# Spreading a decoder layer's late convolutions and transposes, reordering its last normalisation, and splitting the last gated block into halves

### What does this kernel compute?

```python
D_MODEL, BATCH, SEQ = 1024, 8, 2048   # conv and retention 512 wide each, 4 heads of 128
def _short_conv_mixer(cg, xin, bg, conv_w):
    u = cg * xin
    up = jnp.pad(u, ((0, 0), (CONV_K - 1, 0), (0, 0)))
    s = u.shape[1]
    return bg * (conv_w[0] * up[:, 0:s] + conv_w[1] * up[:, 1:s + 1] + conv_w[2] * up[:, 2:s + 2])
...
for layer in range(DEPTH):
    mod = silu(c) @ ada_w[layer] + ada_b[layer]
    shift_m, scale_m, gate_m, shift_f, scale_f, gate_f = jnp.split(mod, 6, axis=-1)
    h = x * (1.0 + scale_m) + shift_m
    mix = _hybrid_mixer(h, w_in[layer], conv_w[layer], w_out[layer])
    x = _layernorm(DN_ALPHA * x + gate_m * mix, ln1_g[layer], ln1_b[layer])
    h = x * (1.0 + scale_f) + shift_f
    ff = (silu(h @ w_gate[layer]) * (h @ w_up[layer])) @ w_down[layer]
    x = _layernorm(DN_ALPHA * x + gate_f * ff, ln2_g[layer], ln2_b[layer])
```

### What was edited?

The late convolutions (12 to 15) are laid out part by part over tiles 8 to 11, two of them interleaved. Of tiles 15 to 17, the output halves stand singly among the transposes, and one more output tile (11) is moved there from the feed-forward block. In the last normalisation the centred product of a tile follows directly behind its statistics, where it stood behind the next tile's down product, and the scaling on ScalarE (and the bias on GpSimd) moves forward by one tile with it. The gate and up products of the last 512 tokens in the last group are made as two passes of 256 tokens over the same 7 weight slices; the down products of tiles 12 and 13 stand in the second pass, those of 14 and 15 behind it. The diff, cut:

```diff
         F[n] = [[c[0]], [], [c[1]] + ada(n - 1), [c[2]]]
-    F[8] = [x(3, 0, 2), x(3, 2, 4), x(3, 4, 6) + ada(7), x(3, 6, 8)]
-    for n, i in ((9, 12), (11, 15)):
-        c = conv(i)
-        F[n] = [[c[0]], [], [c[1]], [c[2]]]
-    c, d = conv(13), conv(14)
-    F[10] = [[c[0]], [c[1]], [c[2], d[0]], [d[1], d[2]]]
+    F[7][3] += x(3, 0, 2)
+    F[8] = [x(3, 2, 4), x(3, 4, 6), x(3, 6, 8) + ada(7), [("c1", 12)]]
+    F[9] = [[("c2", 12)], [("c1", 13)], [("c3", 12)], [("c2", 13)]]
+    F[10] = [[("c1", 14)], [("c3", 13)], [("c2", 14)], [("c1", 15)]]
+    F[11] = [[("c3", 14)], [], [("c2", 15)], [("c3", 15)]]
     for n in (12, 13, 14):
         a, b = out(2 * n - 24), out(2 * n - 23)
         F[n] = [[a[0]], [a[1]], [b[0]], [b[1]]]
     a, b = out(6), out(7)
-    F[15] = [h2(0, 0, 2), h2(0, 2, 3), [a[0]] + h2(0, 3, 4) + [a[1]], h2(0, 4, 5) + [b[0]] + h2(0, 5, 6) + [b[1]]]
-    a, b = out(8), out(9)
-    F[16] = [[a[0]], [a[1]] + h2(0, 6, 8), [b[0], b[1]] + h2(1, 0, 2), h2(1, 2, 4)]
-    F[17] = [h2(1, 4, 5), h2(1, 5, 8), out(10), []]
+    F[15] = [h2(0, 0, 2), h2(0, 2, 4), [a[0]], [a[1]] + h2(0, 4, 5) + [b[0]] + h2(0, 5, 6) + [b[1]]]
+    a, b, c, d = out(8), out(9), out(10), out(11)
+    F[16] = [[a[0]], h2(0, 6, 7) + [a[1]] + h2(0, 7, 8), [b[0]], [b[1]] + h2(1, 0, 1)]
+    F[17] = [h2(1, 1, 2) + [c[0]] + h2(1, 2, 3), [c[1]] + h2(1, 3, 5), h2(1, 5, 6) + [d[0]] + h2(1, 6, 8) + [d[1]], []]
...
-        P.append(("gu", k, len(loads) - 1 if li is None else li, gi, fi, b))
+        P.append(("gu", k, len(loads) - 1 if li is None else li, gi, fi, b, 0))
...
         P.append(("aff", fi))
-        P.append(("out", 11 + fi))
-    extra = {3: [("out", 14), ("h2", 2, 0)], 4: [("out", 15), ("h2", 2, 1)], 5: [("h2", 2, 2), ("h2", 2, 3), ("norm", 15)],
+        P.append(("out", 12 + fi))
+    extra = {3: [("out", 15), ("h2", 2, 0)], 4: [("h2", 2, 1), ("h2", 2, 2)], 5: [("h2", 2, 3), ("norm", 15)],
...
-    for fi in range(7):
-        P.append(("gu", k, len(loads) - 7 + fi, 2, fi, 3))
-        k += 1
-        if fi % 2 == 0:
-            P.append(("dn", 2, 8 + fi // 2))
-    P.extend(("dn", 2, n) for n in range(12, 16))
+    for part in (1, 2):
+        for fi in range(7):
+            P.append(("gu", k, len(loads) - 7 + fi, 2, fi, 3, part))
+            k += 1
+            if part == 1 and fi % 2 == 0:
+                P.append(("dn", 2, 8 + fi // 2))
+            if part == 2 and fi in (2, 5):
+                P.append(("dn", 2, 12 + fi // 3))
+    P.extend(("dn", 2, n) for n in range(14, 16))
     return P, loads
+
+
+PART = {0: slice(0, 512), 1: slice(0, 256), 2: slice(256, 512)}
...
+        a_done = {(gi, b, t): max(k for k in range(len(GU)) if GU[k][1] == gi and GU[k][3] == b and PART[GU[k][4]].start <= 128 * t) + 1
+                  for gi in range(3) for b in range(4) for t in range(4)}
...
-                        ins = e.matmul(ps[pb + gu], lhsT=wgu[w][:, gu, kc, :], rhs=h2T[b][:, kc, :], start=(kc == 0), stop=(kc == 7))
+                        ins = e.matmul(ps[pb + gu][:, 0:ncol], lhsT=wgu[w][:, gu, kc, :], rhs=h2T[b][:, kc, cs],
+                                       start=(kc == 0), stop=(kc == 7))
...
-                e.wait_ge(s["dve_a"], a_done[gi, tb])
+                e.wait_ge(s["dve_a"], a_done[gi, tb, t])
...
                     e.wait_ge(s["dve_a"], k - 3)
-                e.activation(out=sgate[k % 4], in_=ps[2 * (k % 2)], func=AF.Silu).then_inc(s["act_si"], 1)
+                cs = PART[GU[k][4]]
+                ncol = cs.stop - cs.start
+                e.activation(out=sgate[k % 4][:, 0:ncol], in_=ps[2 * (k % 2)][:, 0:ncol], func=AF.Silu).then_inc(s["act_si"], 1)
...
             qk_evac(NT - 1)
+            fill(FILL[16][1][0])
             x1_norm(6)
-            for it in FILL[16][0] + FILL[16][1]:
-                fill(it)
+            fill(FILL[16][1][2])
             y_evac(NT - 2)
             x1_norm(7)
+            norm_heads(NT - 1)
             silu(0)
-            norm_heads(NT - 1)
-            for it in FILL[16][2]:
+            for it in FILL[16][3]:
                 fill(it)
             x1_norm(8)
             silu(1)
-            for it in FILL[16][3]:
-                fill(it)
+            for it in FILL[17][0]:
+                fill(it)
+            x1_norm(9)
             y_evac(NT - 1)
-            for it in FILL[17][0]:
-                fill(it)
-            x1_norm(9)
+            for it in FILL[17][1]:
+                fill(it)
             silu(2)
-            for it in FILL[17][1] + FILL[17][2]:
+            x1_norm(10)
+            for it in FILL[17][2]:
                 fill(it)
...
-                elif p[0] == "dn" and p[1] == 2 and 1 <= p[2] < NT - 1:
-                    x2_norm(p[2] - 1)
+                elif p[0] == "dn" and p[1] == 2 and p[2] < NT - 2:
+                    x2_norm(p[2])
...
                 for it in before_S:
-                    fill(it)
+                    if it[0] != "c2":
+                        fill(it)
                 mask(n - 1)
                 e.wait_ge(s["pe_T"], n)
                 if n > 1:
...
                 e.tensor_tensor(out=U32, in0=ps[6].rearrange("p (h i) -> p h i", h=4), in1=U32, op=ALU.add).then_inc(s["dve_u32a"], 1)
                 if n >= 13:
                     shift_row1(2 * n - 25)
-                for it in before_qk:
+                for it in [i for i in before_S if i[0] == "c2"] + before_qk:
                     gated([it])
                     fill(it)
...
+                e.tensor_tensor(out=aT[:, b, fi, cs], in0=ps[2 * (k % 2) + 1][:, 0:ncol], in1=sgate[k % 4][:, 0:ncol],
+                                op=ALU.mult).then_inc(s["dve_a"], 1)
...
-            def finish_x2(n):
-
+            def center_half(n, half):
+                hs = slice(half * 512, (half + 1) * 512)
                 e.wait_ge(s["dve_mv2"], n + 1)
+                e.wait_ge(d_out[n % 4], 16 * (n // 4))
+                e.scalar_tensor_tensor(out=xn3[n % 4][:, hs], in0=R[n][:, hs], scalar=l2[n % 2]["mv"][:, 0:1], in1=lng[:, hs],
+                                       op0=ALU.subtract, op1=ALU.mult).then_inc(s["dve_lng2"], 1)
+
+            def finish_half(n, half):
+                hs = slice(half * 512, (half + 1) * 512)
+                xh = xn3[n % 4][:, hs]
                 e.wait_ge(s["pl_rstd2"], n + 1)
-                e.wait_ge(d_out[n % 4], 16 * (n // 4))
-                for half in range(2):
-                    hs = slice(half * 512, (half + 1) * 512)
-                    xh = xn3[n % 4][:, hs]
-                    e.scalar_tensor_tensor(out=xh, in0=R[n][:, hs], scalar=l2[n % 2]["mv"][:, 0:1], in1=lng[:, hs], op0=ALU.subtract,
-                                           op1=ALU.mult).then_inc(s["dve_lng2"], 1)
-                    e.wait_ge(s["dve_lng2"], NT - 2 + 2 * (n - NT + 2) + half + 1)
-                    e.scalar_tensor_tensor(out=xh, in0=xh, scalar=l2[n % 2]["rstd"][:, 0:1], in1=lnb[:, hs],
-                                           op0=ALU.mult, op1=ALU.add).then_inc(s["dve_last"], 1)
+                e.wait_ge(s["dve_lng2"], n + 1 if n < NT - 1 else NT + half)
+                e.scalar_tensor_tensor(out=xh, in0=xh, scalar=l2[n % 2]["rstd"][:, 0:1], in1=lnb[:, hs],
+                                       op0=ALU.mult, op1=ALU.add).then_inc(s["dve_last"], 1)
 
             for p in P[3:]:
                 if p[0] == "gu":
...
                     n = p[2]
                     down_add(p[1], n, pair(p))
                     if p[1] == 2:
-                        if 1 <= n < NT - 1:
-                            center_x2(n - 1)
                         e.wait_ge(s["dve_dn"], 2 * NT * 2 + 2 * n + 2)
                         if n >= 2:
                             e.wait_ge(s["pl_ve2"], n - 1)
                         stats(R[n], l2[n % 2], s["dve_bn2"], s["dve_mv2"], n)
-            finish_x2(NT - 2)
-            finish_x2(NT - 1)
+                        if n < NT - 1:
+                            center_x2(n)
+            center_half(NT - 1, 0)
+            center_half(NT - 1, 1)
+            for n in (NT - 2, NT - 1):
+                for half in range(2):
+                    finish_half(n, half)
...
-                    if 2 <= n:
-                        affine_x2(n - 2)
                     rstd_row(n, l2[n % 2], s["dve_mv2"], s["pl_ve2"], s["pl_rstd2"], s["act_x2"])
+                    if 1 <= n < NT - 1:
+                        affine_x2(n - 1)
```

More of the change, by code:

```diff
@@ L328, in build @@
         load_first = [min(k for k in range(len(GU)) if GU[k][0] == i) for i in range(len(LOADS))]
-        a_done = {(gi, b): max(k for k in range(len(GU)) if GU[k][1] == gi and GU[k][3] == b) + 1 for gi in range(3) for b in range(4)}
+        a_done = {(gi, b, t): max(k for k in range(len(GU)) if GU[k][1] == gi and GU[k][3] == b and PART[GU[k][4]].start <= 128 * t) + 1
+                  for gi in range(3) for b in range(4) for t in range(4)}
         def wslot(li):
@@ L586, in gate_up @@
             def gate_up(k):
```

(59 more changed lines are left out.)

### What does the profiler show before the change?

The page is one execution under the profiler, slowest core; times in us unless marked ns, Lnnn a source line. Parts: engine busy times, 40 slices in busy tenths (PEclk is TensorE's granted clock), DMA queues, the critical chain, the costliest instruction groups (busy, mean ns, idle before and its releaser), DMA issues.

```text
span 868.5 us, 12638 instructions; the slowest of 8 cores (864.0 to 868.5 us)
## 1 busy us (share of the span) xinstructions
PE 781.8 (90%) x4168; PEld 385.4 (44%) x4248; DVE 452.1 (52%) x740; ACT 220.2 (25%) x384; POOL 313.9 (36%) x333
## 2 busy tenths in 40 slices
PE   0388999999989998899999999999999999999982
PEld 0334445445445444544554444444444444444440
DVE  0046455766466773557558854321124422279778
ACT  1021354435522453622541100011110011112221
POOL 4002235763734573222336610123320036455434
PEclk9689999999999999999999999999999999999995
DMA  8999998762202390248869940146362039782213
GB/s 172 177 155 210 206 187 165 127 97 51 68 25 74 97 146 26 74 75 120 121 75 149 153 62 1 30 92 97 54 94 24 1 62 151 80 101 95 97 49 121
DMA packets 108958, 85.96 MB, mean 99 GB/s; under 512 B 79712, under 2 KB 95328, under 8 KB 108896
## 3 DMA queue, kind: packets, MB, share of 16 engines
q0 software_dynamic: 94640, 39.33, 40.9%
q1 hardware_dynamic: 14256, 45.83, 15.8%
HBM read 116.08 MB, written 8.39 MB: 143 GB/s over the span
## 4 chain that ended last, share of the span: by engine, by line
PE 78%; DVE 8%; issue 5%; DMA 5%; POOL 2%; ACT 1%; DVEq 0%; another core or an unknown queue 0%; POOLq 0%; ACTq 0%
PE ps L598 34%; PE ps L624 16%; PE ps L358 8%; PE ps L367 6%; DMA arena<-w_in 5%; PE ps L437 5%; PE ps L375 3%; PE ps L444 1%; PE ps L352 1%; DVE arena L972 1%; DVE arena L857 1%; DVE arena L900 1%; PE ps L461 1%; DVE arena L889 1%; DVE arena L888 1%
## 5 line engine op out<-in xcount | busy, mean ns | idle before, releaser
L598 PE MATMUL ps<-arena 128*128 128x512 bf16 x1378 | 305.9, 379 | 2.1 <-ACT arena L704 0.5
L598 PEld LDWEIGHTS ps<-arena 128*128 128x128 bf16 x1408 | 137.7, 98 | 164.8 <-issue 0.5
L624 PE MATMUL ps<-arena 128*128 128x512 bf16 x691 | 155.2, 382 | 2.8 <-DVE arena L1055 2.1
L1017 DVE TENSOR_TENSOR arena<-ps,arena 128x512 bf16<-128x512 f32 x88 | 60.5, 690 | 170.2 <-PE ps L598 158.1
L777 ACT ACTIVATE arena<-ps 128x512 f32<-128x512 f32 x88 | 51.9, 594 | 289.0 <-PE ps L598 289.0
L624 PEld LDWEIGHTS ps<-arena 128*128 128x128 bf16 x704 | 69.2, 98 | 86.7 <-issue 4.8
L358 PE MATMUL ps<-arena 128*128 128x512 bf16 x372 | 88.5, 386 | 14.0 <-DMA arena<-w_in 4.0
L1218 POOL TENSOR_TENSOR arena<-arena 128x1024 bf16<-128x1024 f32 x22 | 52.0, 2365 | 99.3 <-PE ps L624 99.2
L367 PE MATMUL ps<-arena 128*128 128x512 bf16 x370 | 86.7, 383 | 0.8
L1152 POOL DMA_DIRECT2D arena<-w_gate x37 | 34.6, 934 | 131.0 <-PE ps L598 130.8
L437 PE MATMUL ps<-arena 128*128 128x512 bf16 x248 | 59.7, 387 | 5.1 <-DVE arena L915 2.9
(11 more groups left out here) (89 smaller groups left out, 783.2 us busy)
## 6 DMA issues: line engine op xcount, KB each, us to landing
arena<-x SPq DMA_DIRECT2D x32, 512.0 KB, 6.9
arena<-w_down SPq DMA_DIRECT2D x22, 512.0 KB, 4.6
arena<-w_gate POOLq DMA_DIRECT2D x37, 256.0 KB, 4.7
arena<-w_up POOLq DMA_DIRECT2D x37, 256.0 KB, 6.2
arena<-ada_w POOLq DMA_DIRECT2D x8, 1024.0 KB, 13.8
arena<-w_in POOLq DMA_DIRECT2D x7, 1024.0 KB, 65.7
out<-arena SPq DMA_DIRECT2D x14, 512.0 KB, 2.6
arena<-ada_w POOLq DMA_DIRECT2D x2, 2048.0 KB, 31.7
```

The costliest lines, as they stand in the source:

```text
L598: ins = e.matmul(ps[pb + gu], lhsT=wgu[w][:, gu, kc, :], rhs=h2T[b][:, kc, :], start=(kc == 0), stop=(kc == 7))
L624: ins = e.matmul(ps[pb + half], lhsT=aT[:, tb, fi, t * 128:(t + 1) * 128], rhs=wd_s[:, fi, half * 512:(half + 1) * 512], start=(fi == 0), ...
L1017: e.tensor_tensor(out=aT[:, b, fi, :], in0=ps[2 * (k % 2) + 1], in1=sgate[k % 4], op=ALU.mult).then_inc(s["dve_a"], 1)
```

### How long did it take before?

| what | value |
|---|---|
| time, median of 3 runs | 869.75 us (868.0 to 872.42) |
| time of the profiled execution | 870.04 us |
| span of the profiled core (the slowest) | 868.5 us, others from 864.0 us |
| TensorE busy | 781.8 us, 90% of the span |
| VectorE, GpSimd, ScalarE busy | 452.1, 313.9, 220.2 us |
| share of TensorE in the chain that ended last | 78% |
| TensorE busy from 200 to 400 us | 183.5 of 200 us |
| TensorE busy from 400 to 840 us | 438.0 of 440 us |
| TensorE busy after 840 us | 9.1 us |
| granted clock, 240 to 260 and 320 to 340 us | 0.91; 1.00 elsewhere between 100 and 840 us |
| mean of a Silu of 512 columns (L777) | 594 ns |
| last operation of VectorE ends | 866.1 us |

### What was expected?

TensorE was taken to bound the kernel between 100 and 840 us, then VectorE until 866 us. 870 - 6 (late tiles) + 4 (end), with 1 us off for the clock, gave 867 us, range 859 to 876 us.

### Faster or slower?

Change in run time: +1.3%.

The changed kernel takes 881.26 us (median) against 869.54 us before: 11.7 us slower, ratio 1.0128, 95% interval [1.0101, 1.0155]. The profiled execution took 881.06 us, its span is 879.5 us.

What follows compares the result with a forecast made beforehand.

Steps and rivals of the forecast that it cites:

- 6 us won in the late tiles: Late tiles: TensorE loses 16.5 of 200 us, mostly to evacuations of two filler banks; spreading parts wins about 6 us.
- 1 us by the clock there: Late tiles: TensorE's granted clock falls twice to 0.91; 1 us off the time for the clock.
- the loss at the end: Through the last group's 16 tiles: an end about 4 us later than before, relative to the group's start.
- the two falls of the clock to 0.91: Late tiles: the granted clock of TensorE falls twice to 0.91 in the kernel before.
- The wait for the residual of an output half: Late tiles: TensorE's single wait of 2.9 us on an output tile's residual, among the filler-bank evacuations to be shortened.
- the loop of adds, statistics, centred product, scaling, Silu and product: Last group: ScalarE scales tile n before the next Silu; period 6.7 to 7 us against TensorE's about 6.5 us.
- the warning: Slower, near 875 us, if the loop also waits for GpSimd's reciprocal deviation and spread tiles win only 2 us.
- one exposed wait: Last down products wait for the last product behind tile 13's scaling, nothing covering it, about 5 to 6 us.

Runs made afterwards that it cites:

- the spread tiles alone: Kernel before with only the new order of the fillers (late tiles, second output tile moved there), normalisation and one pass as before: 861.48 us against 869.76 us, ratio 0.9904.

### Why was the prediction wrong?

It forecast 867 us: 6 us won in the late tiles, 1 us by the clock there, about 4 us lost at the end. Measured were 881.26 us against 869.54 us before, slower, and outside the range of 859 to 876 us. The step that failed is the loss at the end.

1. **The main cause.** ScalarE works through its list in order, and the change put the scaling of a tile ahead of the next Silu, where it waits for that tile's own reciprocal deviation on GpSimd. The next gate and up products on TensorE wait for the banks that this Silu and its product free. With the 256-token passes TensorE has too little other work to cover that. Shown by one exchange: with everything as changed, and only the scaling put behind the first following Silu, the kernel took 863.93 us, 17.3 us less; with scaling and bias back by one tile it took 859.77 us, 21.5 us less. The Trainium skill, page "PSUM — Partial Sum Buffer", section "Engine vs sequencer instructions", says that the queues of ScalarE, VectorE and GpSimd are strictly first in, first out. The trace agrees: the first products of 256 tokens were done at 792.5 us, and their Silu started at 803.76 us, behind two scalings at 798.27 and 802.71 us that waited for their deviations (kernel after, TensorE and ScalarE):

```profile
790.62 1.91 PE L605 MATMUL ps<-arena 128*128 128x256 bf16 x16
...
798.27 1.15 ACT L817 ACTIVATE arena<-arena 128x1024 f32<-128x1024 f32 x1 [5.73 <-POOL arena L1172]
...
802.71 1.15 ACT L817 ACTIVATE arena<-arena 128x1024 f32<-128x1024 f32 x1 [3.29 <-POOL arena L1172]
803.76 0.36 ACT L789 ACTIVATE arena<-ps 128x256 f32<-128x256 f32 x1
```

   In all, ScalarE stood idle for 87.4 us ahead of the 14 scalings; that alone is not the price, for it was 71.9 us before the change and 81.2 us in the run with one pass, which took 862.50 us. It costs where TensorE runs out of other work.

2. **The late tiles: about right in size, in part for another reason.** The prediction had 6 us from shorter waits on the filler banks and 1 us from the clock. With the spread tiles alone the kernel took 861.48 us against 869.76 us: 8.3 us (95% interval 6.9 to 9.7 us). Of the two falls of the clock to 0.91, the one from 240 to 260 us is gone (1.00); in place of the one from 320 to 340 us there are 0.96 and 0.95 in the two slices from 300 to 340 us. By the two traces some 3.2 us of the gain were there before the convolutions that moved: VectorE's step of the recurrence starts 0.6 us earlier than before in tile 4 and 3.8 us earlier in tile 7. In these tiles VectorE now takes the modulation ahead of a convolution's product, which the prediction did not name; this part was not run alone. The wait for the residual of an output half, 2.9 us, which the prediction listed among those to be won back, is 3.1 us in sum after the change. So that the total came out near the forecast is partly luck.

3. **The end: the term that failed, +4 us forecast and +19.8 us measured** (881.26 less 861.48 us, the time with the spread tiles alone). The prediction saw the loop of adds, statistics, centred product, scaling, Silu and product, and that it outlasts TensorE's 6.5 us for a pair of gate and up products and a down product. Three sizes were off.
   - The loop was put at 6.7 to 7 us, with the centred product as the last thing that the scaling waits for. The trace shows mostly 7.2 to 7.6 us from scaling to scaling in the stretches with one down product to each pair of products (once 6.9), because the deviation comes last: it took 1.34 us beside the centred product (mean 1.22 us in this group, 0.59 us before). The prediction named this as the way in which the time ends slower, near 875 us, together with a gain of only 2 us in the late tiles. That would be a loss of about 7 us. The loop did wait for the deviation, so the warning had the cause right; but the gain was 8 us, and the loss 19.8 us.
   - Only one exposed wait was counted, 5 to 6 us behind tile 13; that one came, with 5.06 us. Not counted were 2.6 and 5.0 us in the first pass, where the lag of the first eight tiles falls due, and 3.9 and 3.2 us behind tiles 11 and 12. In the second pass every tile is exposed: the third pair of gate and up products behind a down product needs the banks of the first, whose Silu stands behind the scaling. From scaling to scaling that pass takes 13.3 us (kernel after, ScalarE):

```profile
831.64 1.15 ACT L817 ACTIVATE arena<-arena 128x1024 f32<-128x1024 f32 x1 [5.89 <-POOL arena L1172]
...
844.93 1.15 ACT L817 ACTIVATE arena<-arena 128x1024 f32<-128x1024 f32 x1 [8.89 <-POOL arena L1172]
...
858.24 1.15 ACT L817 ACTIVATE arena<-arena 128x1024 f32<-128x1024 f32 x1 [9.23 <-POOL arena L1172]
```

   Three pairs of half-width products and a down product are about 8.3 us of TensorE at full clock, an estimate from the run with scaling and bias put back by one tile, where two such pairs start 3.5 us ahead of a down product, and that one 3.0 us ahead of the next pair (TensorE, that run):

```profile
796.37 3.66 PE L605 MATMUL ps<-arena 128*128 128x256 bf16 x32
799.86 3.19 PE L632 MATMUL ps<-arena 128*128 128x512 bf16 x14
802.88 3.66 PE L605 MATMUL ps<-arena 128*128 128x256 bf16 x32
```

   - The clock was not priced at the end. Behind its waits TensorE came back at less than full clock, as the timeline shows (kernel after, TensorE):

```profile
804.80 3.57 PE L605 MATMUL ps<-arena 128*128 128x256 bf16 x16 [4.98 <-DVE arena L1037]
808.16 4.08 PE L632 MATMUL ps<-arena 128*128 128x512 bf16 x13
...
833.74 3.49 PE L605 MATMUL ps<-arena 128*128 128x256 bf16 x16 [3.93 <-DVE arena L1037]
...
847.03 3.15 PE L605 MATMUL ps<-arena 128*128 128x256 bf16 x16 [3.21 <-DVE arena L1037]
...
853.47 1.91 PE L605 MATMUL ps<-arena 128*128 128x256 bf16 x16
...
860.43 8.23 PE L632 MATMUL ps<-arena 128*128 128x512 bf16 x27 [5.06 <-DVE arena L1037]
```

   The same 16 matmuls of 256 columns take 1.91 us without a wait ahead of them and 3.15 to 3.57 us behind waits of 3.2 to 5.0 us. With 3.19 us for one down product and 6.2 us for two at full clock, these five stretches lost 1.66 + 0.89 + 1.58 + 1.24 + 2.0 = 7.4 us. The windows view (start and end, length, then busy time of PE, PEld, DVE, ACT, POOL, then granted clock, DMA share, GB/s) of the kernel after gives a granted clock of 0.85 for the stretch:

```profile
800.00:869.00 69.00, 50.38 (x284) 30.99 (x290) 35.18 (x59) 12.06 (x21) 27.80 (x24) 0.85 0.15 62
```

   With the spread tiles alone it was 1.00 until TensorE's last matmul:

```profile
800.00:843.00 43.00, 40.48 (x187) 18.04 (x185) 32.52 (x42) 9.35 (x13) 18.33 (x18) 1.00 0.18 70
```

4. **The account of the end.** From the first down product of the last group to TensorE's last matmul it is 122.9 us after the change (745.7 to 868.7 us) and 95.7 us with the spread tiles alone (746.9 to 842.6 us): 27.3 us more. Of these, 18.4 us are waits (20.5 against 2.1 us) and 7.4 us the clock; 1.5 us stay open. What the change was laid out to shorten, the time from the last matmul to the end of the span, did fall, from 18.9 to 10.8 us: 8.1 us back. That leaves 19.2 us. The two spans (879.5 and 861.5 us) differ by 18.0 us, because the last group began 1.2 us earlier in the profiled execution of the changed kernel; that of the spread tiles alone took 863.07 us, 1.6 us above its median.

5. **Two parts that cost only together.** With the spread tiles kept, the two passes of 256 tokens with the normalisation in its old order took 862.01 us, and the new normalisation with one pass 862.50 us, against 861.48 us with neither. Each alone makes TensorE take longer for the last group (6.8 and 5.7 us) and gives nearly all of it back in a shorter end (6.5 and 4.9 us); together they make TensorE take 27.3 us longer and give back 8.1 us. In one pass TensorE's two whole pairs of products to a down product outlast the loop, and in the old normalisation the loop is shorter (6.0 and 9.2 us from scaling to scaling in the two passes). The prediction followed both parts together, but trusted a sum of durations in which each hop came out at its best.

### What carries over to other kernels?

Before an operation is moved forward in an engine's list, look at what stands behind it in that list and what the limiting engine needs of that: moved ahead of a Silu, a scaling that nobody was in a hurry for cost 17 us here. When two engines feed each other through a third, add up the whole way round with the slowest arrival at every wait (here the deviation on GpSimd, not the centred product), and compare it with the work that the limiting engine has in one turn; cutting that work into smaller pieces made the same loop bite here. And if TensorE starts to wait, price the matmuls behind the waits at the clock that the rows show there.

### What did the runs show of the hardware?

A reciprocal deviation of 128 numbers on GpSimd took 0.59 us on average in the last group before and 1.22 us after, when VectorE's centred product with two operands from SBUF ran beside it; the other way round, a centred product that started beside GpSimd's bias took 3.32 us instead of 1.27. The rows of the deviation in the last group (times, then busy us and mean ns), kernel before, then after:

```profile
L1140 POOL TENSOR_TENSOR arena<-arena 128x1 f32<-128x1 f32 x16 | 9.4, 585 | 2.4 <-POOL arena L1138 0.2
```

```profile
L1172 POOL TENSOR_TENSOR arena<-arena 128x1 f32<-128x1 f32 x16 | 19.5, 1222 | 2.4 <-POOL arena L1170 0.2
```

So the change turned a long stall of VectorE into a short one of GpSimd, but on the path of ScalarE. The Trainium skill, page "SBUF — State Buffer", section "Who interferes with whom", says that a VectorE instruction with two SBUF inputs contends with a GpSimd instruction that reads SBUF, and that the order of issue decides which of the two is blocked. Both cases agree: in each the one that started later was stretched (the deviation of 1.34 us started at 808.15 us, 0.36 us behind a centred product; the centred product of 3.32 us at 839.97 us, 0.12 us behind a bias). In the run with scaling and bias put back by one tile the deviation was stretched as much (1.22 us) and the kernel took 859.77 us: the stall was dear only where the next Silu stood behind the scaling that waited for it.
